# Two look-ahead numbers in the last stage of a streaming-encoder block: 5 and 3 units instead of 8 and 2

## The chip, the cores and the metric

The kernel runs on 8 cores of one Trainium2 chip. Each core computes 128 of the 1024 tokens and nothing passes between the cores. The metric is the device time of the slowest core in microseconds. Three runs of the kernel before gave 319.07, 319.19 and 319.93 us, a median of 319.19.

## The reference

One residual block on x (1 x 1024 x 1024, float32): h = RMSNorm(x), one projection of h into eight parts, a pooling branch A and a retention branch B, both gated, each projected to 1024 columns, merged, projected once more, added to x and normalised. The end is what matters here:

```python
yb = retention(qf, kf, vf) * silu(r_gate)
yb = yb @ w_b                              # 2048 x 1024
merged = sigmoid(g_a) * ya + sigmoid(g_b) * yb
x = x + merged @ w_o                       # 1024 x 1024
return rms_norm(x, norm_out)
```

## The kernel before

Products are made in three passes of TensorE: every operand is split into a high part (rounded to the matmul's input type) and a low part (the rest), and hi x hi, hi x lo and lo x hi are summed in PSUM (lines 477 to 479). Weights come in units of 128 x 1024 float32, 512 KB, 114 of them, numbered in the order in which TensorE uses them. One unit takes these steps:

- SyncE issues its load into one of 5 raw buffers (`w_raw`, line 443). The load waits until the unit that was there, five before it, has been split.
- ScalarE copies it to the high part in a ring of 10 buffers (`ring_hi`, `wide_hi` and `far_hi` by place, line 740). It waits for the load and for TensorE's last use of that place.
- VectorE subtracts, raw less high, into the low part (`ring_lo`, `wide_lo`, `far_lo`, line 962).
- TensorE multiplies: six matmuls of 128 x 512 for each unit of w_b or w_o.

Each engine goes through one list in order. TensorE goes through `STEPS`, written out by hand. ScalarE, VectorE and SyncE go through `WORK`, which `split_order()` makes from `STEPS`: before each step it puts in all units up to the number used by the steps so far, the step itself among them, plus `ahead`. An entry `("ahead", n)` in `STEPS` sets that number from there on. So `ahead` says how many units stand in the lists of ScalarE and VectorE in front of the work that follows a step.

The last stage, with the work that ScalarE and VectorE do for each step:

- w_b is multiplied in two halves of 512 columns, units 90 to 97 and 98 to 105. When a half is complete, VectorE makes two operations: `merged` = product x g_b (line 1192) and `merged` += g_a (line 1195).
- m_turn 0 and m_turn 1: TensorE turns a half of `merged` with four transposes (line 638), ScalarE copies the result to `m_hi`, VectorE makes `m_lo`. m_turn 0 stands on TensorE between the sixth and the seventh unit of w_b's second half, m_turn 1 behind the first two units of w_o.
- w_o: units 106 to 113, into `pair`. The first four units use the first half of the turned `merged`, the last four (110 to 113) the second.
- The end: x is added (line 1211), squares are summed, the gain and the root are applied and the result is stored.

Of the kernel before, what the change touches and what calls it, by code (L numbers as in the profile page):

```python
# [92 lines left out]
def block(name, i, first=0, last=None):  # L93
    return (name, i, first, BLOCK_UNITS[name] if last is None else last)
# [39 lines left out]
    block("sum_x", 4), ("ahead", 4), ("ahead", 2), ("ahead", 8), block("values", 3), block("sum_x", 5),  # L134
    block("values", 4), block("sum_x", 6), block("values", 5), block("sum_x", 7), block("values", 6),
    block("values", 7), ("o_norm", 0), block("g_b", 0, 2, 4), ("yb_turn", 0), ("yb_turn", 1), block("g_b", 1),
    ("yb_turn", 2), ("yb_turn", 3), block("w_b", 0), ("ahead", 2), block("w_b", 1, 0, 6), ("m_turn", 0), block("w_b", 1, 6, 8), block("w_o", 0, 0, 2), ("m_turn", 1),
    block("w_o", 0, 2, 8),
]

# [1201 lines left out]
```

How the kernel before makes its waits and increments, by code:

```python
        def wait_wk_lo(engine, h, part):  # L391
            engine.wait_ge(wk_lo_s, len(WK_PIECES) - 1 + part if h == 0 else wk_hi_split(h, part))
# [24 lines left out]
            def load(n):  # L418
                kind = LOADS[n]
                r = n % RAW
                if n >= RAW:
                    old = LOADS[n - RAW]
                    if old[0] == "unit":
                        sp.wait_ge(w_lo_s, old[1] + 1)
                    elif old[0] == "wk":
                        wait_wk_lo(sp, old[1], old[2])
                    elif old[0] == "own":
                        sp.wait_ge(own_lo_s, KT // 2 * (old[1] + 1))
                    else:
                        sp.wait_ge(x_sq, STATS.index(old[1]) + 1)
                if kind[0] == "stat":
                    src = x_rows[kind[1]]
                elif kind[0] == "unit" and kind[1] in SUM_UNITS:
                    src = x_cols[SUM_UNITS[kind[1]]]
                else:
                    src = wstream[n]
                if kind == ("stat", BEFORE):
                    sp.dma_start(w_raw[0:BEFORE_ROWS, r, :], src[0:BEFORE_ROWS]).then_inc(raw_in[r], 16)
                elif kind[0] == "own":
                    sp.dma_start(w_raw[:, r, 0:KT // 2 * ROW], own_turned[kind[1]]).then_inc(raw_in[r], 16)
                else:
                    sp.dma_start(w_raw[:, r, :], src).then_inc(raw_in[r], 16)
# [62 lines left out]
            def more_keys(h, part, half):  # L506
                pe.wait_ge(pair_free[half], h)
                for k in range(KT):
```

## Time and profile before

| | us |
|---|---|
| median of 3 runs | 319.19 |
| time of the profiled execution | 317.27 |
| its span, slowest core (7) | 315.4 |
| spans of the 8 cores | 310.8 to 315.4 |
| spans of cores 0 and 2 | 314.5 and 314.2 |
| TensorE busy | 298.6 |
| VectorE busy | 241.2 |
| ScalarE busy | 184.2 |

The profile is that of the slowest core. Times are counted from the span's start. A busy TensorE is not one at its peak, since matmuls overlap: a row gives 0.39 us for a matmul, while the next one starts 0.23 us later. So the starts are what to read, and the idle time in brackets, which is counted from the modelled end, is somewhat less than the time lost.

### The profile page before, as it was taken

The numbers are of one execution on the slowest core, as the hardware profiler recorded it, in microseconds if no ns is written. First come the engines' busy times: TensorE is split into PE (matmuls) and PEld (weight loads), VectorE is DVE, ScalarE is ACT, GpSimd is POOL, SyncE is SP. The second block draws the span as 40 slices with busy tenths as digits, with TensorE's granted clock in tenths as the row PEclk, the third lists the DMA queues.
The fourth block names the chain that finished last, engine by engine and source line by source line (L and its number), as shares of the span: only waits on it lengthen the run. The fifth ranks groups of instructions, "written<-read, shape, count | busy, mean of one in ns | idle before, by whom it ended". The sixth has DMA issues, their size and how long they took to land.

```text
span 315.4 us, 4946 instructions; the slowest of 8 cores (310.8 to 315.4 us)
## 1 busy us (share of the span) xinstructions
PE 298.6 (95%) x1504; PEld 252.2 (80%) x1504; DVE 241.2 (76%) x299; ACT 184.2 (58%) x255; POOL 11.2 (4%) x29
## 2 busy tenths in 40 slices
PE   6889999999999999999999999999999976999992
PEld 5767788899989898888888888888888855888771
DVE  0668878588888568999696899687687396977793
ACT  3664646752625557355464689576667369655552
POOL 1000010000002000000000000000000004000001
PEclk9799999999999999999999999999999999999998
DMA  5999799876869886689819998999988879699541
GB/s 155 291 331 318 193 275 330 257 263 211 250 189 282 258 253 202 180 246 275 272 35 265 317 297 262 279 275 301 305 241 278 297 250 300 184 314 297 192 164 67
DMA packets 23289, 78.47 MB, mean 249 GB/s; under 512 B 2720, under 2 KB 3616, under 8 KB 23264
## 3 DMA queue, kind: packets, MB, share of 16 engines
q1 hardware_dynamic: 22656, 76.61, 79.3%
q0 software_dynamic: 320, 1.31, 1.3%
q8 instruction: 13, 0.21, 0.3%
q10 hardware_dynamic: 288, 0.24, 0.2%
q14 instruction: 12, 0.10, 0.2%
HBM read 77.62 MB, written 0.52 MB: 248 GB/s over the span
## 4 chain that ended last, share of the span: by engine, by line
PE 62%; DMA 19%; DVE 6%; issue 4%; ACT 4%; SPq 2%; POOL 0%; POOLq 0%; ACTq 0%; DVEq 0%
DMA w_raw<-in_wstream 16%; PE pair L477 9%; PE pair L479 9%; PE pair L478 9%; PE proj L477 8%; PE proj L478 8%; PE proj L479 8%; PE proj L558 4%; DMA x_raw<-in_x_turned 4%; PE turn L654 3%; DVE ring_lo L962 3%; SPq L448 1%; PE proj L559 1%; PE turn L638 1%; ACT ring_hi L740 1%
## 5 line engine op out<-in xcount | busy, mean ns | idle before, releaser
L740 ACT ACTIVATE ring_hi<-w_raw 128x1024 fp32r<-128x1024 f32 x81 | 84.8, 1059 | 59.1 <-DMA w_raw<-in_wstream 32.1
L962 DVE TENSOR_TENSOR ring_lo<-w_raw,ring_hi 128x1024 fp32r<-128x1024 f32 x81 | 96.1, 1222 | 22.0 <-ACT ring_hi L740 20.9
L477 PE MATMUL pair<-x_hl,wk_hi 128*128 128x512 f32 x128 | 51.3, 400 | 3.7 <-DVE x_hl L965 3.7
L478 PE MATMUL pair<-x_hl,wk_hi 128*128 128x512 f32 x128 | 50.6, 395 | 0.0
L479 PE MATMUL pair<-x_hl,wk_lo 128*128 128x512 f32 x128 | 50.4, 394 | 0.0
L477 PE MATMUL proj<-ring_hi,own_hl 128*128 128x512 f32 x82 | 32.7, 398 | 0.0
L478 PE MATMUL proj<-ring_lo,own_hl 128*128 128x512 f32 x82 | 32.4, 395 | 0.0
L479 PE MATMUL proj<-ring_hi,own_hl 128*128 128x512 f32 x82 | 32.2, 393 | 0.0
L477 PEld LDWEIGHTS pair<-x_hl,wk_hi 128*128 128x128 f32 x128 | 24.4, 190 | 9.7 <-issue 4.8
L479 PEld LDWEIGHTS pair<-x_hl,wk_lo 128*128 128x128 f32 x128 | 24.5, 191 | 5.3
L478 PEld LDWEIGHTS pair<-x_hl,wk_hi 128*128 128x128 f32 x128 | 24.5, 191 | 4.8
L962 DVE TENSOR_TENSOR far_lo<-w_raw,far_hi 128x1024 fp32r<-128x1024 f32 x19 | 22.8, 1222 | 6.5 <-ACT far_hi L740 6.4
L740 ACT ACTIVATE far_hi<-w_raw 128x1024 fp32r<-128x1024 f32 x19 | 19.9, 1061 | 8.0 <-DMA w_raw<-in_wstream 7.5
L740 ACT ACTIVATE wk_hi<-w_raw 128x1024 fp32r<-128x1024 f32 (+1 forms) x11 | 9.1, 824 | 18.1 <-PE pair L479 9.4
L962 DVE TENSOR_TENSOR wide_lo<-w_raw,wide_hi 128x1024 fp32r<-128x1024 f32 x14 | 17.0, 1222 | 3.2 <-ACT wide_hi L740 3.0
L962 DVE TENSOR_TENSOR wk_lo<-w_raw,wk_hi 128x1024 fp32r<-128x1024 f32 (+1 forms) x11 | 10.2, 931 | 10.7 <-ACT wk_hi L740 10.5
L479 PEld LDWEIGHTS proj<-ring_hi,own_hl 128*128 128x128 f32 x82 | 15.4, 188 | 3.6
L477 PEld LDWEIGHTS proj<-ring_hi,own_hl 128*128 128x128 f32 x82 | 15.4, 188 | 3.4
L478 PEld LDWEIGHTS proj<-ring_lo,own_hl 128*128 128x128 f32 x82 | 15.4, 188 | 3.2
L740 ACT ACTIVATE wide_hi<-w_raw 128x1024 fp32r<-128x1024 f32 x14 | 14.7, 1059 | 4.7 <-DMA w_raw<-in_wstream 4.3
L965 DVE SCALAR_TENSOR_TENSOR x_hl<-x_raw,gain,x_hl 128x512 fp32r<-128x512 f32 (+1 forms) x12 | 10.9, 928 | 7.7 <-ACT x_hl L740 7.6
L558 PE MATMUL proj<-own_hl,ring_hi 128*128 128x264 f32 (+3 forms) x64 | 16.6, 345 | 0.0
(197 smaller groups left out, 561.4 us busy)
## 6 DMA issues: line engine op xcount, KB each, us to landing
w_raw<-in_wstream SPq DMA_DIRECT2D x113, 512.0 KB, 5.9
w_raw<-in_x_rows SPq DMA_DIRECT2D x9, 512.0 KB, 5.7
w_raw<-in_x_cols SPq DMA_DIRECT2D x8, 512.0 KB, 6.5
x_raw<-in_x_turned SPq DMA_DIRECT2D x8, 256.0 KB, 7.9
x_raw<-in_x_turned SPq DMA_DIRECT2D x4, 512.0 KB, 12.0
decay<-in_decays POOLq DMA_DIRECT2D x4, 320.0 KB, 6.6
trig_k<-in_trig_k SPq DMA_DIRECT2D x2, 512.0 KB, 16.8
w_raw<-in_own_turned SPq DMA_DIRECT2D x2, 376.0 KB, 15.9
```

What stands on the lines that cost most here:

```text
L448: sp.dma_start(x_raw[:, k, first:last], x_turned[k][:, first:last]).then_inc(x_in[n], 16)
L477: nc.tensor.matmul(dst, a_hi, b_hi, start=first, stop=False)
L478: nc.tensor.matmul(dst, a_hi, b_lo, start=False, stop=False)
L479: return nc.tensor.matmul(dst, a_lo, b_hi, start=False, stop=last)
L558: nc.tensor.matmul(both, wh[:, cols], own_hl[:, :, k, 0:rows], start=k == 0, stop=False)
L559: mm = nc.tensor.matmul(bank[:, 0:rows], wl[:, cols], own_hi[:, k, 0:rows], start=False, stop=k == KT - 1)
L638: mm = nc.tensor.transpose(bank[:, c * P:(c + 1) * P], src(c), ident)
L654: mm = nc.tensor.matmul(bank[:, cols], keys[:, j, s * TOK:(s + 1) * TOK], q_t[:, 2 * h + j, queries], start=j == 0, stop=j == 1)
L740: return nc.scalar.activation(dst, src, ACT.Copy, scale=scale)
L962: return nc.vector.tensor_tensor(dst, src, hi.bitcast(F32), ALU.subtract)
L965: return nc.vector.scalar_tensor_tensor(out=dst, in0=src, scalar=scale, in1=hi.bitcast(F32), op0=ALU.mult, op1=ALU.subtract)
```

## The change

In `STEPS`, `("ahead", 5)` is put in front of w_b's first half, where 8 held before, and `("ahead", 3)` takes the place of `("ahead", 2)` in front of w_b's second half.

```diff
-    ("yb_turn", 2), ("yb_turn", 3), block("w_b", 0), ("ahead", 2), block("w_b", 1, 0, 6), ("m_turn", 0), block("w_b", 1, 6, 8), block("w_o", 0, 0, 2), ("m_turn", 1),
+    ("yb_turn", 2), ("yb_turn", 3), ("ahead", 5), block("w_b", 0), ("ahead", 3), block("w_b", 1, 0, 6), ("m_turn", 0), block("w_b", 1, 6, 8), block("w_o", 0, 0, 2), ("m_turn", 1),
```

TensorE's own list stays as it is. What `split_order()` makes of it for the other engines, from unit 98 on, where "merged" is the pair of VectorE's operations and a number is a unit:

```
before: 98-105 | merged 0 | m_turn 0 | 106 107 | merged 1 | 108 109 | m_turn 1 | 110-113
after:  98-102 | merged 0 | 103-106 | m_turn 0 | 107 108 | merged 1 | 109 110 | m_turn 1 | 111-113
```

The loads are issued in the order of the units in both.

## Rows read from the trace of the kernel before

**Rows 1.** the page: the span, and each engine's busy time

```profile
span 315.4 us, 4946 instructions; the slowest of 8 cores (310.8 to 315.4 us)
...
PE 298.6 (95%) x1504; PEld 252.2 (80%) x1504; DVE 241.2 (76%) x299; ACT 184.2 (58%) x255; POOL 11.2 (4%) x29
```

**Rows 2.** timeline of TensorE, core 7: start us, us, instruction, idle before

```profile
284.62 0.39 PE L477 MATMUL proj<-ring_hi,yb_hi 128*128 128x512 f32 x1
...
292.56 0.39 PE L479 MATMUL proj<-far_hi,yb_lo 128*128 128x512 f32 x1
293.11 0.63 PE L638 MATMUL turn<-const,merged 128*128 128x128 f32 x4 [0.16 <-issue]
293.49 0.49 PE L477 MATMUL proj<-far_hi,yb_hi 128*128 128x512 f32 x1
...
296.13 0.39 PE L479 MATMUL proj<-far_hi,yb_lo 128*128 128x512 f32 x1
296.85 0.47 PE L477 MATMUL pair<-ring_hi,m_hi 128*128 128x512 f32 x1 [0.33 <-DVE ring_lo L962]
...
299.68 0.60 PE L638 MATMUL turn<-const,merged 128*128 128x128 f32 x4
300.52 0.47 PE L477 MATMUL pair<-ring_hi,m_hi 128*128 128x512 f32 x1 [0.25 <-DVE ring_lo L962]
...
303.39 0.47 PE L477 MATMUL pair<-ring_hi,m_hi 128*128 128x512 f32 x1
303.70 0.40 PE L478 MATMUL pair<-ring_lo,m_hi 128*128 128x512 f32 x1
```

**Rows 3.** timeline of VectorE, core 7

```profile
285.33 1.23 DVE L962 TENSOR_TENSOR wide_lo<-w_raw,wide_hi 128x1024 fp32r<-128x1024 f32 x1 [0.89 <-ACT wide_hi L740]
...
290.23 1.22 DVE L962 TENSOR_TENSOR far_lo<-w_raw,far_hi 128x1024 fp32r<-128x1024 f32 x1 [1.08 <-ACT far_hi L740]
...
292.16 0.69 DVE L1195 TENSOR_TENSOR merged<-merged,g_a 128x512 f32<-128x512 f32 x1
...
295.48 2.36 DVE L962 TENSOR_TENSOR ring_lo<-w_raw,ring_hi 128x1024 fp32r<-128x1024 f32 x2 [0.26 <-ACT ring_hi L740]
...
298.55 0.69 DVE L1195 TENSOR_TENSOR merged<-merged,g_a 128x512 f32<-128x512 f32 x1
299.15 2.35 DVE L962 TENSOR_TENSOR ring_lo<-w_raw,ring_hi 128x1024 fp32r<-128x1024 f32 x2
301.43 0.69 DVE L962 TENSOR_TENSOR m_lo<-turn,m_hi 128x512 fp32r<-128x512 f32 x1
302.03 1.22 DVE L962 TENSOR_TENSOR ring_lo<-w_raw,ring_hi 128x1024 fp32r<-128x1024 f32 x1
```

**Rows 4.** timeline of ScalarE, core 7

```profile
293.83 0.60 ACT L740 ACTIVATE m_hi<-turn 128x512 fp32r<-128x512 f32 x1 [3.70 <-PE turn L638]
294.32 3.89 ACT L740 ACTIVATE ring_hi<-w_raw 128x1024 fp32r<-128x1024 f32 x4
```

**Rows 5.** instructions on `w_raw`, SyncE, core 7, loads 106 to 108

```profile
L443 SPq DMA_DIRECT2D w_raw<-in_wstream x3: 328/328/328, 284.5 to 287.9; - x3
...
DMA to landing us min/median/max: 5.7/5.8/5.8
```

**Rows 6.** timelines of cores 0 (two rows), 2 and 5

```profile
292.19 0.63 PE L638 MATMUL turn<-const,merged 128*128 128x128 f32 x4 [1.29 <-DVE merged L1195]
...
291.25 0.69 DVE L1195 TENSOR_TENSOR merged<-merged,g_a 128x512 f32<-128x512 f32 x1
...
291.92 0.63 PE L638 MATMUL turn<-const,merged 128*128 128x128 f32 x4 [0.36 <-DVE merged L1195]
...
305.15 0.36 PE L477 MATMUL pair<-far_hi,m_hi 128*128 128x256 f32 x1 [0.22 <-DVE far_lo L962]
```

**Rows 7.** engines by stretch: busy (count) of each, granted clock, DMA share, GB/s

```profile
285.00:290.00 5.00, 5.00 (x24) 4.14 (x23) 3.68 (x3) 3.28 (x4) 0.00 (x0) 1.00 1.01 308
```

**Rows 8.** instructions on `w_raw`, SyncE, core 1, load 108

```profile
DMA to landing us min/median/max: 7.2/7.2/7.2
```

## The prediction

> **What bounds the kernel now.** I read the page first: TensorE is busy for 298.6 of 315.4 us, VectorE for 241.2 [rows 1]. That says where gains can come from, not whether this edit has one, because the edit adds and removes no instruction. It touches only the order of work from the first half of w_b on, the last 30 us. So the second view is the timeline of TensorE there, on core 7, the slowest core [rows 2]. Matmul starts lie 0.227 us apart when nothing holds them: 35 steps from 284.62 to 292.56. Against that cadence the same rows show four holes, and the timelines of VectorE and ScalarE say who made each [rows 3, 4].
>
> - Hole 1, the first turn of `merged` (m_turn 0). It should follow the matmul of 292.56 at 292.79 and starts at 293.11: 0.32 us late. VectorE splits unit 105 from 290.23 and only then does the two operations on `merged`, the second from 292.16 for 0.69 us, to 292.85 [rows 3]. The product that they read was complete at 284.62 [rows 2]; they stood in VectorE's queue behind three splits.
> - Hole 2, the first matmul of w_o (unit 106). From 293.49 twelve matmuls run; the last starts at 296.13, the next should at 296.36 and starts at 296.85: 0.49 late, until `ring_lo` is written [rows 2]. ScalarE copies m_hi at 293.83 and begins the copies of units 106 to 109 only behind it, at 294.32 [rows 4].
> - Hole 3, unit 108. The second turn starts at 299.68. After the first turn the next matmul began 0.38 later (293.11 to 293.49); so 300.06 was due, and 300.52 came: 0.46 late [rows 2]. VectorE splits 108 behind the second pair of `merged` operations, from 299.15 [rows 3].
> - Hole 4, unit 110, at 303.39. The step to the next start is 0.31 instead of 0.23, the mark of a matmul that waited: 0.08 [rows 2]. Its split stands behind m_lo, from 302.03 to 303.25 [rows 3].
>
> The sum is 1.35 us. Behind 303.39 TensorE runs without a hole, and the tail (add, squares, gain, store) hangs on its end; it moves with it.
>
> **The change part by part.** Units are numbered as they are used: 98 to 105 are w_b's second half, 106 to 113 w_o. Replaying the order of splits with 5 and 3 in the place of 8 and 2 gives: units 90 to 102 as before. Then the `merged` pair of the first half comes before units 103 to 106, where it stood behind 103 to 105. Unit 106 stands ahead of m_turn 0's copies, 108 ahead of the second `merged` pair, 110 ahead of m_turn 1's copies. Nothing else moves. SyncE's list keeps its order, but load n waits for split n-5, so loads 108 to 113 are moved by their splits.
>
> - `merged` earlier. The split of 102 ends at 286.56 and w_b's first half ended at 284.62, so the pair doesn't wait for TensorE: it runs 286.5 to 288.0 (two operations of about 0.7 us, 1.48 with the step between them). Turn 0 then starts at 292.79. Gain 0.32. What is queued behind it: splits 103, 104, 105 end at about 289.1, 290.2 and 291.5 (105 is held by its own load as now). TensorE wants 103 at 284.62 + 5 x 6 x 0.227 = 291.4 and 104 at 293.2. Covered by 2.3 us or more, so cost nothing.
> - 106 earlier. Its load is issued at 284.5 and lands 5.7 us later, at 290.2 [rows 5]. VectorE begins 105 at 290.23 [rows 3], so ScalarE has ended its copy by then, and copies 106 from 290.3 to 291.4, VectorE splits it 291.5 to 292.7. It is wanted 3.25 after turn 0 (296.36 less 293.11), at 296.04. Gain 0.49. ScalarE is free again 2.1 us before m_hi at 293.5.
> - 108 ahead of the second `merged` pair. This is the part with two sides. The pair of splits behind m_lo were 106 and 107, now 107 and 108, shifted by the 0.32: 295.16 to 297.52, where they ended at 297.84 [rows 3]. The `merged` pair ends 1.40 behind them as now (299.24 less 297.84), at 298.92. A turn starts 0.25 behind it; core 0 shows that step, where the turn waited for it openly (291.94 to 292.19) [rows 6]. So turn 1 starts at 299.17. TensorE could have had it at 296.04 + 2.75 = 298.79 (2.83 by the rows less the 0.08 of a waited start): a new hole of 0.38 stands where `merged` used to be just in time. Against now the turn is 0.51 earlier. Unit 108 is long ready, so w_o goes on at 299.55 against 300.52: 0.97 in all.
> - 110 ahead of m_turn 1's copies. Splits 109 and 110 end at about 301.2, m_lo (0.69 us, [rows 3]) at 301.8; TensorE wants both 2.87 behind 299.55, at 302.42. Hole 4 goes: 0.08 more, so 1.05 in all. Behind m_lo one split after another ends at 302.9, 304.1 and 305.2; units 111 to 113 are wanted at 303.8, 305.2 and 306.5.
> - Loads. Split 103 is 1.3 us later, so load 108 is issued at 289.2 instead of 287.9 and 109 at 290.3 instead of 289.2. The DMA engines are full there (share 1.01 from 285 to 290 us [rows 7]), so an issue that is later by 1.3 while two older loads are still in the queue costs between 0 and 1.3 us of landing; I take 0, as load 106 lands at 290.2 and 107 is still behind it in the queue when 108 is issued, so its bytes wait there in either order. It lands at 287.9 + 5.8 = 293.7 now [rows 5], or at 295.0 if all 1.3 came through. ScalarE wants 108 at 294.9. Loads 111 to 113 are issued earlier by 2.5 to 4 us, since 106 to 108 are split earlier; on core 5 TensorE waits 0.22 for the last of them now [rows 6].
>
> The slack of load 108 is where I weighed a rule. With full engines the rows give 5.7 to 5.8 us from issue to landing, three loads alike [rows 5], and 7.2 on core 1 [rows 8]. The Trainium skill (DMA: Bandwidth & Descriptors, Anatomy of one DMA) puts a transfer at about 2.0 us plus its bytes at 436 GB/s, an estimate of 3.2 us for 512 KB, and by that load 108 would land at 292.4 with 2.5 us to spare. By that rule rival 3 below could not happen; the rows, nearly twice as long, leave it open.
>
> **The sum.** Profiled time 317.27, span 315.4, 1.9 around it. Core 7 gains 0.32 + 0.49 - 0.30 + 0.46 + 0.08 = 1.05: the 0.30 is the new hole of 0.38 less the 0.08 of the waited start that goes with hole 2. Core 0 has 1.29 us idle before its turn 0, core 2 has 0.36 [rows 6]; their other holes are the same, so they gain about 2.1 and 1.2; they were shorter than core 7 by 0.9 and 1.2 and stay so. Span 314.3, time 316.2. The median of the runs is 319.19, 1.9 above the profiled one; the difference carried over gives 318.15.
>
> **The rivals.**
>
> 1. The slowest core of a timed run is one with a late `merged` pair. The timed runs are longer than the profiled one, and a core is long partly because its loads come late; core 0's 1.29 would then be taken in place of core 7's 0.16. Gain 1.5 to 2.2, about 317.3. For it: cores 0 and 2, the next longest, have the open wait. Against: core 7, the longest, hardly has it.
> 2. The gain is eaten in part. Either slow cores have turn 0 in time already, which leaves 0.73 (1.05 - 0.32) and 318.5; or load 108 comes 0.5 late, which leaves 0.5 and 318.7. In both the order does what it says, and the time is hard to tell from now.
> 3. Slower: load 108 becomes the bound. It is issued at 289.2 and wanted at 294.9, a slack of 5.7 us, and on core 7 the load takes 5.8 from its present issue; on core 1 the same load takes 7.2 [rows 8]. Were the landing to move with the issue, it would be 0.1 and 1.5 us late. Every such us delays split 108, which now stands in front of the second `merged` pair, and so turn 1, m_hi, m_lo and w_o's second half. It decides from 5.7 + 1.05 = 6.8 us of issue to landing on; at 8 us the time is 318.15 + 2.3 = 320.4. Against it: the 5.8 is made of waiting behind older loads, which a later issue shortens.
> 4. The edit does nothing, as TensorE is busy for 95% [rows 1] and none of its work is gone. The four holes speak against that: they lie on the last chain, and three of them are this order's own. It would give 319.2.
>
> **How the numbers follow.** Forecast 318.15 with 0.58; rival 1 with 0.14; rival 2 with 0.15; rival 3 with 0.09; rival 4 with 0.04. About 0.3% (0.96 us) is what a measurement of this kernel can tell from no change, so 318.23 is the border, and the forecast stands almost on it. Of the forecast's own share I put 0.36 beyond the border and 0.22 within, since late `merged` pairs on slow cores push only one way. Faster: 0.36 + 0.14 = 0.50. Slower: rival 3 beyond 320.1 and a bit of its smaller forms, 0.08. Same: 0.42. Range 317.2 to 319.1: down to rival 1's 2.0, up to rival 4, without rival 3 and half of rival 1's far end.
>
> **What would show it.** In the changed profile of the slowest core: turn 0 starts 0.23 behind the last matmul, no idle mark; no idle before the first w_o matmul; turn 1 has an idle mark of 0.1 to 0.4 released by VectorE's `merged`, and this is the sole hole left before w_o's end; m_lo ends half a us before unit 110's matmuls; the distance from turn 0 to the last w_o matmul is shorter by 0.7. The prediction is wrong if ScalarE waits for the load of 108 or 110 by more than 1 us in front of m_turn's copies, if turn 1's hole is over 1 us, or if the stretch before 284 us is not the same as now.

## The result, and the profile after

The changed kernel took 316.8 us in the median of 4 runs (316.05 to 317.33), the kernel before 319.48 beside it: ratio 0.9932, interval 0.9908 to 0.9955, so 1.4 to 2.9 us shorter. In a second comparison it was 0.9931 (0.9903 to 0.9958). Both intervals lie wholly below 1, so the kernel is faster. The size was not met: 1.05 us was forecast and about 2.2 came (0.68% of 319.48), and 316.8 lies under the stated range, which began at 317.2. Rival 1 (317.3) was nearer than the forecast. Executions in which some cores ran longer at a lower granted clock (0.81 to 0.96), and two more of 6 and 3 that are named below, are left out of every average here.

The page of the changed kernel and the spans of four of its cores. TensorE's busy time is the same as before to the decimal [rows 1].

```profile
span 314.7 us, 4946 instructions; the slowest of 8 cores (309.6 to 314.7 us)
...
PE 298.6 (95%) x1504; PEld 252.1 (80%) x1504; DVE 241.9 (77%) x299; ACT 185.3 (59%) x255; POOL 10.7 (3%) x29
```

```profile
core 0: 309.6 us, clock 0.988
...
core 2: 313.8 us, clock 0.988
...
core 6: 314.7 us, clock 0.992
core 7: 313.8 us, clock 0.986
```

The profiled executions themselves, 317.27 and 316.58 us, differ by 0.7 only. An execution is as long as its slowest core, and cores of one execution differ by 5 us, from 309.6 to 314.7 here. One pair of traces cannot carry a difference of 2 us. What it can carry is the order of the steps, so here are the three timelines of the slowest core (6), which answer to [rows 2 to 4]. TensorE (start us, us, instruction, idle before):

```profile
292.40 0.60 PE L638 MATMUL turn<-const,merged 128*128 128x128 f32 x4
...
295.61 0.39 PE L477 MATMUL pair<-ring_hi,m_hi 128*128 128x512 f32 x1
...
299.54 0.63 PE L638 MATMUL turn<-const,merged 128*128 128x128 f32 x4 [1.05 <-DVE merged L1195]
299.93 0.49 PE L477 MATMUL pair<-ring_hi,m_hi 128*128 128x512 f32 x1
...
302.79 0.39 PE L477 MATMUL pair<-ring_hi,m_hi 128*128 128x512 f32 x1
```

VectorE:

```profile
286.28 1.22 DVE L962 TENSOR_TENSOR wide_lo<-w_raw,wide_hi 128x1024 fp32r<-128x1024 f32 x1 [2.30 <-ACT wide_hi L740]
...
288.21 0.69 DVE L1195 TENSOR_TENSOR merged<-merged,g_a 128x512 f32<-128x512 f32 x1
288.82 3.49 DVE L962 TENSOR_TENSOR far_lo<-w_raw,far_hi 128x1024 fp32r<-128x1024 f32 x3
292.23 1.22 DVE L962 TENSOR_TENSOR ring_lo<-w_raw,ring_hi 128x1024 fp32r<-128x1024 f32 x1
...
296.67 1.23 DVE L962 TENSOR_TENSOR ring_lo<-w_raw,ring_hi 128x1024 fp32r<-128x1024 f32 x1 [0.70 <-ACT ring_hi L740]
...
298.60 0.69 DVE L1195 TENSOR_TENSOR merged<-merged,g_a 128x512 f32<-128x512 f32 x1
```

ScalarE:

```profile
290.96 1.06 ACT L740 ACTIVATE ring_hi<-w_raw 128x1024 fp32r<-128x1024 f32 x1 [0.21 <-DMA w_raw<-in_wstream]
293.10 0.60 ACT L740 ACTIVATE m_hi<-turn 128x512 fp32r<-128x512 f32 x1 [1.08 <-PE turn L638]
...
295.50 1.06 ACT L740 ACTIVATE ring_hi<-w_raw 128x1024 fp32r<-128x1024 f32 x1 [0.86 <-DMA w_raw<-in_wstream]
```

Turn 0 has no idle mark. VectorE has split unit 102 at 287.5, does the first `merged` pair until 288.9, and only then splits 103 to 105 (`far_lo` x3) and 106 (`ring_lo`, 292.23). The first matmul of w_o (295.61) has no idle mark either. All that is as forecast: holes 1 and 2 are gone, and 299.93 follows turn 1 by 0.39, so hole 3 at unit 108 is gone too.

But turn 1 waits 1.05 us for `merged`. The chain is in the other two views. ScalarE idles 0.86 in front of 295.50, the copy of unit 108, for the load. VectorE splits 108 from 296.67, and the second `merged` pair, queued behind it, ends at 299.29. On core 7 of the same execution the load was in time, and turn 1 has the small wait that was forecast:

```profile
291.82 0.60 PE L638 MATMUL turn<-const,merged 128*128 128x128 f32 x4
...
298.17 0.63 PE L638 MATMUL turn<-const,merged 128*128 128x128 f32 x4 [0.27 <-DVE merged L1195]
```

Turn 0 to turn 1 is 6.35 us on core 7 (forecast 6.38) and 7.14 on core 6. One of the signs that the prediction named for being wrong is therefore there on the slowest core: the hole at turn 1 is over 1 us. ScalarE's wait for load 108, 0.86 us, stays just under its sign.

### The profile page after: what moved, and what is told of

Same layout as the page of the kernel before. It is cut to its first block, busy times and chain, and to the rows that moved or that the text cites. A ratio compares the mean times of both kernels' runs of the same rounds, so it can differ in the third digit from the quotient of the medians.

```text
span 314.7 us, 4946 instructions; the slowest of 8 cores (309.6 to 314.7 us)
## 1 busy us (share of the span) xinstructions
PE 298.6 (95%) x1504; PEld 252.1 (80%) x1504; DVE 241.9 (77%) x299; ACT 185.3 (59%) x255; POOL 10.7 (3%) x29
## 4 chain that ended last, share of the span: by engine, by line
PE 43%; DMA 31%; DVE 10%; issue 5%; ACT 5%; SPq 4%; POOLq 0%; DVEq 0%; ACTq 0%
DMA w_raw<-in_wstream 25%; PE pair L477 6%; PE pair L479 6%; PE pair L478 6%; PE proj L477 5%; PE proj L478 5%; PE proj L479 5%; DMA w_raw<-in_x_cols 4%; PE proj L558 4%; PE turn L654 3%; DVE ring_lo L962 3%; ACT ring_hi L740 2%; DMA trig_q<-in_trig_q 2%; SPq L448 2%; DVE far_lo L962 2%
## 5 line engine op out<-in xcount | busy, mean ns | idle before, releaser
L740 ACT ACTIVATE wk_hi<-w_raw 128x1024 fp32r<-128x1024 f32 (+1 forms) x11 | 9.0, 822 | 15.6 <-DMA w_raw<-in_wstream 12.8
```

Source lines behind the costliest of these rows:

```text
L740: return nc.scalar.activation(dst, src, ACT.Copy, scale=scale)
```

## The experiments

Theory A: `merged` 0 is late in the kernel before on the cores that set the time, by far more than core 7's 0.32 us. Theory B: the tail gives the forecast 1.05 us and the rest is chance in the loads ahead of it. A second question is load 108. Kernels are named by their two numbers: "8, 3" keeps 8 and changes 2 to 3; "8, 2" is the kernel before.

Each kernel was run five rounds beside the kernel before, except one. Besides the ratio I use the spans of all eight cores of each execution: their mean over the cores is steadier (standard error 0.1 to 0.3 us) than the slowest core (0.2 to 0.4). Both columns are differences of averages against the kernel before on the same chip, so the error of a difference is 0.1 to 0.5 us.

| kernel | ratio (95% interval) | mean core, us | slowest core, us |
|---|---|---|---|
| before against itself | 0.9999 (0.9968 to 1.0029) | +0.1 | 0.0 |
| 5, 3 (the change) | 0.9931 (0.9903 to 0.9958) | -1.4 | -2.0 |
| 5, 2 | 0.9986 (0.9957 to 1.0015) | -0.2 | -0.6 |
| 8, 3 | 0.9970 (0.9943 to 0.9998) | -0.9 | -0.9 |
| 8, 3 again | 0.9978 (0.9960 to 0.9995) | -0.7 | -0.7 |
| 6, 3 | 0.9940 (0.9916 to 0.9964) | -1.4 | -2.0 |
| 6, 3 again | 0.9936 (0.9906 to 0.9965) | -1.8 | -2.1 |
| 5, 3, 2, 3 | 0.9930 (0.9903 to 0.9956) | -1.5 | -2.0 |
| 6, 3, 2, 3 | 0.9945 (0.9918 to 0.9972) | -1.5 | -1.7 |
| 9, 2 | 1.0068 (1.0043 to 1.0092) | +1.3 | +1.6 |

The traces give the steps. This table has means over the eight cores, from starts in TensorE's timeline: from the first matmul of w_b to turn 0 (19.17 where nothing waits), from turn 0 to the first matmul of w_o, from there to turn 1, and from turn 0 to the end of the span.

```
kernel          w_b to turn 0   turn 0 to w_o   w_o to turn 1   turn 0 to end
before               19.69           3.73            2.82           22.46
before, 2nd          19.60           3.72            2.82           22.39
before, 3rd          19.58           3.72            2.83           22.57
5, 3                 19.16           3.21            3.60           22.10
5, 3, 2nd            19.18           3.20            3.33           21.82
5, 2                 19.17           3.71            2.83           22.49
8, 3                 19.30           3.22            3.16           21.55
8, 3, 2nd            20.25           3.42            3.10           21.79
6, 3                 19.17           3.20            3.15           21.53
6, 3, 2nd            19.18           3.20            3.19           21.57
5, 3, 2, 3           19.18           3.20            2.73           21.52
6, 3, 2, 3           19.18           3.20            2.73           21.35
9, 2                 21.50           3.98            2.73           22.55
```

### The change again

> The changed kernel once more, against the kernel before. Theory A (the four holes of the tail, with merged 0 very late on whichever core is slowest in a run): 1.5 to 2.7 us shorter than before. Theory B (the tail gives 1.05 us, the rest of the first comparison was chance in the loads of the long stretch ahead of it): 0.7 to 1.3 us shorter. In the profile of both: turn 0 follows its matmul at 0.23 us on every core, turn 1 waits 0.3 us for merged where load 108 is in time and 0.8 to 1.6 us where it is not.

Measured 2.0 us shorter on the slowest core (standard error 0.3), 1.4 in the mean over the cores: theory A's number. The same gain came twice, and the kernel before against itself gives 0.0, so the excess over 1.05 us is not chance; where it sits is still to be found. Turn 0 waits on no core. Of the 16 cores of the two executions, 9 have the 3.15 us from w_o to turn 1 and 7 have 3.25 to 4.50.

### One number at a time

The two diffs show the piece of the line that differs from the changed kernel; the rest of the line is left out.

```diff
-("ahead", 5), block("w_b", 0), ("ahead", 3), block("w_b", 1, 0, 6)
+("ahead", 5), block("w_b", 0), ("ahead", 2), block("w_b", 1, 0, 6)
```

> Only the first number is changed (5, then 2): merged 0 comes ahead of splits 103 to 105; 106, 108 and 110 stay where they were. Theory A: it takes the larger part of the gain, 1 to 2 us, since late merged 0 on slow cores is what costs; holes 2, 3 and 4 (0.49, 0.46, 0.08) stay. Theory B: 0.3 us shorter than before, the 0.32 of core 7.

```diff
-("yb_turn", 3), ("ahead", 5), block("w_b", 0), ("ahead", 3)
+("yb_turn", 3), block("w_b", 0), ("ahead", 3)
```

> Only the second number is changed (8, then 3): merged 0 stays behind splits 103 to 105; 106, 108 and 110 move forward. Theory A: 0.5 to 0.9 us shorter than before, with turn 0 late by 0 to 2 us, core by core. Theory B: 0.73 us shorter and the larger part of the gain. If this one has the whole gain of 5 and 3, merged 0 was not worth anything.

Each does to the timeline what it should. With 5 and 2, slowest core, turn 0 is free and the holes of [rows 2] at 106 and 108 stand as before:

```profile
291.03 0.60 PE L638 MATMUL turn<-const,merged 128*128 128x128 f32 x4
...
294.75 0.47 PE L477 MATMUL pair<-ring_hi,m_hi 128*128 128x512 f32 x1 [0.35 <-DVE ring_lo L962]
...
298.42 0.47 PE L477 MATMUL pair<-ring_hi,m_hi 128*128 128x512 f32 x1 [0.23 <-DVE ring_lo L962]
```

With 8 and 3 those two are gone and turn 0 may be late. In time neither carries the gain alone: 0.6 and 0.9 us on the slowest core (standard errors 0.4), against 2.0 together, and the first isn't told from no change. For 5 and 2 theory A's 1 to 2 us was a miss; 0.2 in the mean and 0.6 on the slowest core fit theory B's 0.3 better. For 8 and 3 the two theories expected nearly the same, 0.5 to 0.9 and 0.73, and 0.9 fits both.

> 8 and 3 again, beside 6 and 3 on the same chip: the two differ in merged 0 alone (behind split 105 or in front of split 104). Theory A (late merged 0 costs more on the slowest core than in the mean): this one is 0.3 to 0.5 us longer than 6 and 3 in the mean over cores and 0.7 to 1.3 us longer on the slowest core. Theory B: 0.3 us in both.

> 6 and 3 again: 1.4 us shorter than before in the mean over cores, 1.8 to 2.2 on the slowest core (theory A) or the same 1.4 on both (theory B).

These two differ in the place of `merged` 0 alone, on the same chip: 1.0 us in the mean over cores (standard error 0.3), 1.4 on the slowest (0.5), 0.9978 against 0.9936 in ratio. The averages of 6 and 3 leave out two executions of 318.9 us; with them the differences are 0.7 (0.4) and 1.0 (0.5). Theory B said 0.3 in both, theory A 0.3 to 0.5 in the mean and 0.7 to 1.3 on the slowest core. So the slowest core's price of a late `merged` 0 is 1.0 to 1.4 us by this pair, and known to half a microsecond only. Against the kernel before, 6 and 3 is 1.8 and 2.1 us shorter (1.4 and 1.6 with those two executions). Core 0 of 8 and 3 shows how far one core can go:

```profile
292.72 0.63 PE L638 MATMUL turn<-const,merged 128*128 128x128 f32 x4 [2.47 <-DVE merged L1195]
```

### How late is turn 0 in the kernel before?

> The kernel before against itself: shows what two series of the same kernel differ by, and gives one more execution with all eight cores. Theory A (what sets the time is a slow core on which merged 0 is late, by more than core 7's 0.32 us): the slowest core loses 0.5 us or more in front of turn 0, or the mean over cores is 0.4 or more. Theory B: 0.3 or less on the slowest core and 0.2 in the mean.

> One more execution of the kernel before, for its eight cores. Theory A: about a third of the cores have turn 0 late by 0.3 us or more, and these are longer than the other cores by 1 to 2 us in the mean.

Core 0 of the third execution, VectorE and TensorE. The load of unit 105 came late (ScalarE waited 1.55 us for it before its copy at 290.24), its split ends at 292.62, the `merged` pair stands behind it until 294.02, turn 0 starts at 294.28 after 1.19 us of idle. This is hole 1 of the prediction four times as large as in [rows 2]; the hole at 106 in the second row is the same as there.

```profile
291.40 1.23 DVE L962 TENSOR_TENSOR far_lo<-w_raw,far_hi 128x1024 fp32r<-128x1024 f32 x1 [1.39 <-ACT far_hi L740]
292.54 0.69 DVE L1192 TENSOR_TENSOR merged<-proj,g_b 128x512 f32<-128x512 f32 x1
293.33 0.69 DVE L1195 TENSOR_TENSOR merged<-merged,g_a 128x512 f32<-128x512 f32 x1
```

```profile
294.28 0.63 PE L638 MATMUL turn<-const,merged 128*128 128x128 f32 x4 [1.19 <-DVE merged L1195]
...
298.02 0.47 PE L477 MATMUL pair<-ring_hi,m_hi 128*128 128x512 f32 x1 [0.35 <-DVE ring_lo L962]
```

Over the three executions 10 of 24 cores have turn 0 late by 0.3 us or more. These lose 1.09 us in the mean there, and their spans are 1.8 us longer than those of the other 14 in the same executions: the 1.1 of the hole and 0.7 of a later start of w_b. The 0.7 has a standard error of 0.8, and with the two executions of 8 and 3 added, whose order is the same up to there, it is 0.2 (0.6). So it is not shown that a late turn is commoner where the core is long already. Nor is it always on the slowest core: that one lost 0.34, nothing and 1.4 us in the three. The first expectation is split by this: in the second execution the mean over the cores, 0.4, is theory A's, and the slowest core's nothing is theory B's.

The traces also say what the hole is worth to the maximum over the cores. If each core's lateness at turn 0 is taken off its span, the slowest core gets shorter by 0.3, 0 and 0.3 us in the three executions, and by 0.35 and 0.3 in the two of 8 and 3, because another core nearly as long has turn 0 in time. That is less than the 0.45 of the mean over the cores. Theory A was right that turn 0 is late on many cores, and these five executions speak against its claim that the maximum suffers most.

### Pushing `merged` 0 further back

Against the kernel before:

```diff
-("yb_turn", 3), block("w_b", 0), ("ahead", 2)
+("yb_turn", 3), ("ahead", 9), block("w_b", 0), ("ahead", 2)
```

> 9 and 2, from the kernel before: merged 0 stands behind split 106 too, one split further back, and everything behind m_turn 0 but 106 as before. Theory A: turn 0 is later than in the kernel before by about 1.3 us on cores where it was late, the missing hole at 106 gives 0.5 back: 0.6 to 1.2 us slower than before. If late merged 0 is hidden on the slowest core, the kernel is 0.4 to 0.5 faster than before, by the hole at 106 alone.

Slower by 0.43 to 0.92%, 1.4 to 2.9 us, more than theory A's 0.6 to 1.2. Turn 0 is later than in the kernel before by 1.9 us in the mean (21.50 less 19.6), as `merged` 0 now waits for load 106 too. Hole 2 is gone on four cores (3.2 us from turn 0 to w_o), but on the other four that stretch takes 4.6 to 4.8. The reason is under the last heading.

### Load 108

Against the changed kernel:

```diff
-("yb_turn", 3), ("ahead", 5), block("w_b", 0), ("ahead", 3)
+("yb_turn", 3), ("ahead", 6), block("w_b", 0), ("ahead", 3)
```

> 6 and 3: merged 0 stands between splits 103 and 104 instead of in front of 103, so that load 108 is issued about 1.3 us earlier than with 5 and 3. If the later issue is what brings load 108 in late with 5 and 3, turn 1 waits its 0.3 us on all cores but at most one (3.15 us from the first w_o matmul to turn 1), as it does with 8 and 3. If the full queue sets the landing whatever the issue, three or four cores show 3.6 to 4.5 us as with 5 and 3. Time: within 0.5 us of 5 and 3 either way.

With 6 and 3 the stretch from w_o to turn 1 is 3.14 or 3.15 us on all eight cores, and in the second execution on six of eight (3.23 and 3.42 on the others). With 5 and 3 it was longer than 3.2 on 7 of 16. Only the place of split 103 differs, so the later issue of load 108 does it: the full queue doesn't set the landing whatever the issue. In the slowest core after, the load is issued at 290.1 and takes 5.3 us (instructions on `w_raw`, SyncE):

```profile
L443 SPq DMA_DIRECT2D w_raw<-in_wstream x1: 328/328/328, 290.1 to 290.1; - x1
...
DMA to landing us min/median/max: 5.3/5.3/5.3
```

In the slowest core of 6 and 3 it is issued at 288.1 and takes 5.1; turn 1 has its small wait:

```profile
L443 SPq DMA_DIRECT2D w_raw<-in_wstream x1: 328/328/328, 288.1 to 288.1; - x1
...
DMA to landing us min/median/max: 5.1/5.1/5.1
```

```profile
293.41 0.60 PE L638 MATMUL turn<-const,merged 128*128 128x128 f32 x4
...
299.76 0.63 PE L638 MATMUL turn<-const,merged 128*128 128x128 f32 x4 [0.27 <-DVE merged L1195]
```

In these two the load takes nearly as long either way. Over all 16 cores of each kernel, counted from w_b's first matmul, load 108 is issued at 15.6 us with 5 and 3, takes 5.7 and lands at 21.3; with 6 and 3 it is issued at 14.2, takes 6.1 and lands at 20.3. So of 1.4 us of later issue 1.0 comes through and 0.4 is made up in the queue. The time doesn't show it: 6 and 3 (0.9940, 0.9936) and 5 and 3 (0.9932, 0.9931) are alike within their intervals.

### A version past both

```diff
-("m_turn", 0), block("w_b", 1, 6, 8), block("w_o", 0, 0, 2)
+("m_turn", 0), ("ahead", 2), block("w_b", 1, 6, 8), ("ahead", 3), block("w_o", 0, 0, 2)
```

> 5 and 3 as in the change, but 2 in front of the last two units of w_b and 3 again behind them, so that the second merged pair comes in front of split 108. If load and split 108 are what makes turn 1 late, turn 1 loses its hole: from the first w_o matmul to turn 1 2.75 to 2.8 us on every core, against 3.15 to 4.5 with 5 and 3, and the time is 0.4 to 1.0 us below 5 and 3. Rival: split 108 is then too late itself behind the pair, and the same wait stands at the matmul behind turn 1; no difference to 5 and 3.

> 6 and 3, with 2 in front of the last two units of w_b and 3 behind them: merged 0 in front of split 104, merged 1 in front of split 108. The hole of 0.4 us at turn 1 goes, a new one of 0.1 us stands at unit 110 behind m_lo, and load 113 is issued 1.4 us later: 0.2 us shorter than 6 and 3 where that load is in time. If that load is late on the slowest core, no gain over 6 and 3.

The first is the diff on top of 5 and 3, the second on top of 6 and 3. The hole at turn 1 goes on all 16 cores (2.72 or 2.73 us). In its place unit 110 waits 0.1 us for m_lo, which now stands behind three splits. Core 5 of the first, TensorE and VectorE: 296.50 to 299.48 is 2.98 us where 2.87 was forecast.

```profile
290.19 0.60 PE L638 MATMUL turn<-const,merged 128*128 128x128 f32 x4
...
296.12 0.60 PE L638 MATMUL turn<-const,merged 128*128 128x128 f32 x4
...
299.48 0.47 PE L477 MATMUL pair<-ring_hi,m_hi 128*128 128x512 f32 x1
```

```profile
294.53 0.69 DVE L1195 TENSOR_TENSOR merged<-merged,g_a 128x512 f32<-128x512 f32 x1
295.14 3.49 DVE L962 TENSOR_TENSOR ring_lo<-w_raw,ring_hi 128x1024 fp32r<-128x1024 f32 x3
298.55 0.69 DVE L962 TENSOR_TENSOR m_lo<-turn,m_hi 128x512 fp32r<-128x512 f32 x1
```

From turn 0 to the end the undisturbed cores take 21.3 us against 21.5. In time neither is told from 5 and 3 or 6 and 3 (0.9930 and 0.9945): 0.2 us is less than these intervals see. The 0.4 to 1.0 us below 5 and 3 that I expected was a miss; the rival in the same expectation, no difference to 5 and 3, is what the time shows.

## Why the prediction was right in sign and too small

- Hole 1, `merged` 0 ahead of splits 103 to 105: right in mechanism, wrong in size. This is the step that failed. I priced it at 0.32 us from one core of one execution. Over 24 cores the mean is 0.45 (19.62 less 19.17), and the ten late cores average 1.09. The rows that said so were on the table: core 0's 1.29 and core 2's 0.36 [rows 6]. Three pairs of timed kernels differ in this place alone (5, 2 against the kernel before; 5, 3 and 6, 3 against 8, 3). They give 0.2, 0.5 and 0.7 to 1.0 us in the mean over the cores, which fits the traces, and 0.6, 1.1 and 1.0 to 1.4 on the slowest core, with errors of 0.4 to 0.5. The traces account for about 0.3 of the slowest core's share only; what gives it more is not shown.
- Hole 2, unit 106: right. Turn 0 to w_o fell from 3.73 to 3.20 us, 0.53 against 0.49 forecast.
- Turn 1 and hole 3: right where load 108 is in time. The new wait is 0.27 us in the row, w_o to turn 1 is 3.15 (forecast 3.13), and w_o goes on 0.38 to 0.39 later.
- Loads: wrong. I took 0 of a possible 1.3 us because older loads were in the queue. Load 108 is issued 1.5 us later than before (15.6 against 14.1 after w_b's first matmul, over 16 and 24 cores) and lands 1.2 later, so most of it came through. On 7 of 16 cores turn 1 is later for it, by 0.1 to 1.35 us. That is rival 3's mechanism at a smaller size: it took back part of the gain and never turned the sign. Its argument against itself, that a later issue shortens the time in the queue, is worth 0.3 to 0.4 us by these averages. Engines by stretch on core 6 after (busy times, clock, DMA share, GB/s) have shares of 0.88, 0.86 and 0.74, where core 7 before has 1.02, 0.95 and 0.97 in the same stretches; that is one core of each, and part of the fall may come from the later issues themselves.

```profile
286.00:289.00 3.00, 3.00 (x15) 2.45 (x15) 2.61 (x4) 2.26 (x3) 0.00 (x0) 1.00 0.88 328
289.00:291.00 2.00, 2.00 (x10) 1.69 (x9) 2.00 (x2) 1.10 (x2) 0.00 (x0) 1.00 0.86 264
291.00:293.00 2.00, 2.00 (x12) 1.68 (x11) 2.00 (x3) 1.02 (x1) 0.00 (x0) 1.00 0.74 233
```

The rule that I weighed, about 3.2 us for a load of 512 KB (the Trainium skill, DMA: Bandwidth & Descriptors, Anatomy of one DMA), promised 2.5 us to spare; the page fits it to transfers issued by GpSimd, and these are SyncE's. The measured 5.3 decides: ScalarE waited 0.86 for the load.

- Hole 4 and what follows: a bit too small. With load 113 in time, the start of w_o's fifth unit to the start of its eighth is 4.08 us instead of 4.20, so 0.12 and not 0.08. The kernel before also had load 113 late on some cores (4.3 to 5.1 us for that stretch); I named it and priced it at nothing. It is 0.1 us in the mean.
- The sum: the traces give 0.45 at turn 0 and 0.51 behind it (22.47 less 21.96), 0.96 in the mean over cores for 5 and 3, and 0.45 and 0.92 for 6 and 3, 1.37. The timed runs give 1.4 for 5 and 3, and 1.4 and 1.8 for 6 and 3 (1.4 both times with the two long executions). So 6 and 3 adds up for the mean core; for 5 and 3 about 0.5 us is open, with two traces of it whose own means differ by 0.3. The traces of 5 and 3 alone would thus have borne out the forecast of 1.05, although two of its terms were wrong: hole 1 was priced too low and the load's delay at nothing, and the errors have opposite signs. The slowest core gains more than the mean core in all five comparisons of the kernels with 5 or 6 and 3, by 0.1 to 0.6 us. Why it does is open: the lateness of turn 0, taken core by core, doesn't give it.

## What to carry to other kernels

When VectorE or ScalarE splits weights ahead in one list with the work that closes a stage, the look-ahead is a priority: every unit beyond what TensorE needs soon stands in front of the result it waits for, and inherits the lateness of its load. Price such a wait over all cores and, if there are several, all executions, not from the slowest core of one, since the time is a maximum and another core sets it next time. For the maximum, take the wait off each core and look at which core is then the longest. And look at the loads that hang on the splits moved back: here a load issued 1.4 us later landed 1.0 us later.

## What the runs showed of the hardware that I had not expected

A hole can cost more than itself. With 9 and 2, core 2's TensorE stood idle for 2.84 us in front of turn 0; then the four transposes took 1.08 us instead of 0.63 and the next matmuls started 0.43 us apart instead of 0.23. The second view (engines by stretch; the figure before the last two is the granted clock) has the reason: the granted clock is 0.99 up to 294 us, 0.50 to 296, 0.67 in the mean of the next 2 us and 1.00 after, that is 1.2 GHz instead of 2.4 for some 3 us.

```profile
291.09 0.39 PE L479 MATMUL proj<-far_hi,yb_lo 128*128 128x512 f32 x1
294.31 1.08 PE L638 MATMUL turn<-const,merged 128*128 128x128 f32 x4 [2.84 <-DVE merged L1195]
...
296.05 0.63 PE L479 MATMUL proj<-far_hi,yb_lo 128*128 128x512 f32 x1
296.48 0.63 PE L477 MATMUL proj<-far_hi,yb_hi 128*128 128x512 f32 x1
```

```profile
291.00:294.00 3.00, 0.47 (x3) 0.05 (x1) 2.46 (x3) 0.34 (x1) 0.00 (x0) 0.99 0.90 347
294.00:296.00 2.00, 1.69 (x6) 1.57 (x7) 0.06 (x1) 0.51 (x2) 0.00 (x0) 0.50 0.64 174
296.00:298.00 2.00, 2.00 (x7) 1.56 (x6) 1.55 (x2) 2.00 (x4) 0.00 (x0) 0.67 0.29 117
298.00:300.00 2.00, 2.00 (x10) 1.65 (x10) 1.06 (x2) 0.93 (x1) 0.00 (x0) 1.00 0.24 72
```

The price is in the table: 4.6 to 4.8 us from turn 0 to w_o instead of 3.2, about 1.5 us. The clock fell on the cores with 2.84, 2.83, 2.47 and 2.37 us of idle and not on those with 1.34 to 2.04; but with 8 and 3 one core had it after 2.05 and another not after 2.47, so the length of the hole alone doesn't tell. The Trainium skill (TensorE: Matmul & The Clock Gate, Part 1) says that an array left idle drops to 1.2 GHz; the trace agrees with 0.50. None of the 24 cores of the kernel before had such a fall, the longest idle in front of turn 0 there being 1.76 us. Whether some of its timed runs had one, which would account for part of the gain left open above, no run here shows: one fall of that length is 0.0006 in the granted clock averaged over eight cores, about the error of these averages.
